# Scattered gates interleaved with the fetched tile's units and rows on GpSimd, six row buffers, one-hot blocks of 8 tokens

## What was changed

GpSimd scatters only the first five heads (80 gates) ahead of the first tile's units; the other 48 gates follow one by one, each behind a unit and a row. The rows have six buffers in place of three. The row additions are asked for from key 5 on, not 18, and end by key 114, not 118. The one-hot blocks hold 8 tokens, so there are twice as many, of half the size. During the sweep, ScalarE takes its pieces of the choice two steps earlier. GpSimd waits for all rows of the first tile before it fetches the first three of the second one.

```diff
@@ -1021,13 +1021,13 @@
 COMBINE_BANKS = (5, 6, 0, 1)
 HALF_TILES = [(half, t) for t in range(TT) for half in range(2)]
 ROWS, UNITS = 8, 8
-FIRST_ROWS = 3
+FIRST_ROWS = 6
 
 
 ADDED, FIRST, BUILT, SECOND = 0, 1, 2, 3
 TILES = (2, 0, 3, 1)
 TA = P
-HOT = 16
+HOT = 8
 BLOCKS = P // HOT
 BATCH = 4
 
@@ -1056,7 +1056,8 @@
 SWEEP_BUFFERS = 3
 USED = 16
 CHOSEN_EARLY = 1 + (TT - 1) * CHOICE_PIECES + CHOICE_STEPS
-FIRST_ADD, LAST_ADD = 18, 118
+FIRST_ADD, LAST_ADD = 5, 114
+SCATTERED_FIRST = 5
 
 EARLY = (N_KEYS - 12, N_KEYS - 10, N_KEYS - 8, N_KEYS - 7, N_KEYS - 6, N_KEYS - 5, N_KEYS - 4, N_KEYS - 3)
 
@@ -1065,8 +1066,9 @@
     return 1 if j < 6 or j % 2 == 0 else 0
 
 
-def pieces_in_sweep(q):
-    return CHOSEN_EARLY * (q + 1) // SWEEPS - CHOSEN_EARLY * q // SWEEPS
+def pieces_by(q, lead=0):
+
+    return CHOSEN_EARLY * min(max(q + 1 + lead, 0), SWEEPS) // SWEEPS if q >= 0 else 0
 
 
 def sweep_buffer(q):
@@ -1139,8 +1141,9 @@
         self.hot2 = region.tensor("hot2", rows, F16)
         self.weighed = [region.tensor(f"hot2_parts{i}", [P, HOT // TWO, 2, N_KEYS, TWO], F16) for i in range(2)]
         hot_end = region.at
-        self.first_row = [region.tensor("first_row0", [P, D], F32)]
-        small_at = region.at
+        self.first_row = [region.tensor(f"first_row{i}", [P, D], F32) for i in range(FIRST_ROWS - 2)]
+        small_at = self.u_raw_at - 3136
+        assert region.at <= small_at
         self.first_xn = Region(nc, hot_end).tensor("first_xn", [P, KT, P], F32)
 
         stream_end = keep.stream_at + WeightStream.BYTES
@@ -1154,7 +1157,7 @@
         self.u_high = [streaming.tensor(f"u_high{i}", [P, KT, P], F32R) for i in range(U_PAIRS)]
         self.u_low = [streaming.tensor(f"u_low{i}", [P, KT, P], F32R) for i in range(U_PAIRS)]
         self.hidden = [streaming.tensor(f"hidden{i}", [P, TU], F32) for i in range(OUTS)]
-        self.first_row += [streaming.tensor(f"first_row{i}", [P, D], F32) for i in range(1, FIRST_ROWS)]
+        self.first_row += [streaming.tensor(f"first_row{i}", [P, D], F32) for i in range(FIRST_ROWS - 2, FIRST_ROWS)]
         assert streaming.at <= stream_end
 
         region = Region(nc, self.scores_at)
@@ -1451,23 +1454,17 @@
     pool.engine.tensor_tensor(p.first_xn[:, :, :], high, low, ALU.add).then_inc(s.first_joined, 1)
 
 
-def add_gates(m, p):
+def gates_and_first_rows(m, p):
     pool, s = m.pool, m.s
     gates = m.dram["gates"].rearrange("a j t -> (a j t)").rearrange("(n a) -> n a", a=1)
-    pool.wait_ge(s.gates_cleared, 16 * CLEARINGS)
-    pool.wait_ge(s.gates_placed, 1)
-    for head in range(PEER_HEADS):
-        if head:
-            pool.wait_ge(s.gates_added, 16 * PEER_TOPK * head)
-        for i in range(head * PEER_TOPK, (head + 1) * PEER_TOPK):
-            pool.engine.indirect_dma_start(gates, bass.IndirectOffsetOnAxis(p.slot_place[ADDED][:, i:i + 1], 0), p.slot_gate[ADDED][:, i:i + 1], None,
-                                           compute_op=ALU.add).then_inc(s.gates_added, 16)
-
-
-def first_rows_pool(m, p):
-    pool, s = m.pool, m.s
     units = m.dram["first_units"].rearrange("t j a -> (t j a)").rearrange("(n a) -> n a", a=1)
     values = m.dram["peer_v"].rearrange("a b d -> (a b) d")
+
+    def add_gate(i):
+        if i % PEER_TOPK == 0 and i:
+            pool.wait_ge(s.gates_added, 16 * i)
+        pool.engine.indirect_dma_start(gates, bass.IndirectOffsetOnAxis(p.slot_place[ADDED][:, i:i + 1], 0), p.slot_gate[ADDED][:, i:i + 1], None,
+                                       compute_op=ALU.add).then_inc(s.gates_added, 16)
 
     def fetch_unit(i):
         n = i // UNITS
@@ -1482,6 +1479,11 @@
         pool.engine.indirect_dma_start(p.first_row[i % FIRST_ROWS][:, :], None, values,
                                        bass.IndirectOffsetOnAxis(p.first_places[:, i:i + 1], 0)).then_inc(s.rows_arrived[ROWS - FIRST_ROWS + i % FIRST_ROWS], 16)
 
+    pool.wait_ge(s.gates_cleared, 16 * CLEARINGS)
+    pool.wait_ge(s.gates_placed, 1)
+    scattered = SCATTERED_FIRST * PEER_TOPK
+    for i in range(scattered):
+        add_gate(i)
     pool.wait_ge(s.gates_placed, 2)
     pool.wait_ge(s.sweep_summed, SWEEPS)
     for i in range(2):
@@ -1492,6 +1494,9 @@
         if i + UNITS < HK:
             fetch_unit(i + UNITS)
         fetch_row(i)
+        if scattered < HK:
+            add_gate(scattered)
+            scattered += 1
 
 
 
@@ -1637,7 +1642,7 @@
             step = pe.engine.matmul(out, p.first_xn[:, k, :], p.sweep[at][:, :, k, :], start=k == 0, stop=k == KT - 1)
         step.then_inc(s.sweep_summed, 1)
         m.bank_freed[b] = (s.sweep_out, q + 1)
-        for _ in range(BATCH * pieces_in_sweep(q)):
+        for _ in range(BATCH * (pieces_by(q) - pieces_by(q - 1))):
             next(background, None)
 
 
@@ -1651,7 +1656,7 @@
             act.wait_ge(s.sweep_stored[q % 2], USED + 16 * (q // 2))
         act.engine.activation(p.sweep_units[q % 2][:, :, :], m.bank[EARLY_BANKS[q % 4]][:, :].rearrange("p (j a) -> p j a", j=KEYS_AT_ONCE),
                               ACT.Gelu).then_inc(s.sweep_out, 1)
-        for _ in range(pieces_in_sweep(q)):
+        for _ in range(pieces_by(q, 2) - pieces_by(q - 1, 2)):
             next(background, None)
 
 
@@ -1856,6 +1861,7 @@
 
     pool.wait_ge(s.gates_stored, 16 * STORES)
     pool.wait_ge(s.gates_built, P // TWO)
+    pool.wait_ge(s.rows_added, HK)
     for i in range(3):
         fetch_row(i)
     pool.wait_ge(s.hidden_summed, N_KEYS)
@@ -3121,8 +3127,7 @@
     vector_program(m, keep, b, p, w)
     clear_gates(m, b)
     join_first(m, p)
-    add_gates(m, p)
-    first_rows_pool(m, p)
+    gates_and_first_rows(m, p)
     combine_pool(m, p)
     two_pool(m, w)
```

## The computation

```python
def peer(xn, wq, subkeys, u, v):
    ...
        e = i1 * N_KEYS + i2                      # 8 heads x 16 experts for each token
        g = jax.nn.softmax(c_top, axis=-1)
        ue = jnp.take(u, e, axis=0)
        ve = jnp.take(v, e, axis=0)
        act = jax.nn.gelu(jnp.einsum('thkd,td->thk', ue, xb).astype(jnp.float32), approximate=False)
        return jnp.einsum('thk,thkd->td', (g * act).astype(xb.dtype), ve)
```

## The kernel as it stood

| | |
|---|---|
| time, median of 3 runs | 2042.73 us (2042.24 to 2052.4) |
| the profiled execution, its time / span | 2054.4 us / 2053.1 us |
| busy, share of the span: TensorE, VectorE, GpSimd, ScalarE | 92%, 65%, 46%, 35% |
| chain that ended last: GpSimd, gates scattered (L1463) | 10% |
| chain that ended last: DMA of fetched first rows | 3% |
| GpSimd gates (L1463), x128 | 217.6 us busy, 1700 ns each |
| GpSimd units (L1476), x128 | 156.7 us busy, 1225 ns each |
| GpSimd rows (L1482), x128 | 167.7 us busy, 1310 ns each |
| VectorE row additions (L1753), x128 | 164.5 us busy, 106.4 us idle ahead of them |

### Profiler output for the unedited kernel

One profiled execution on the slowest core, in us unless ns is written; L12 is line 12 of the kernel. 1 busy time (PEld: TensorE's weight loads), 2 busy tenths in 40 slices (PEclk: granted clock), 3 DMA queues, 4 the chain that ended last, 5 costly groups with the idle time before them and its releaser, 6 DMA issues.

```text
span 2053.1 us, 23883 instructions
## 1 busy us (share of the span) xinstructions
PE 1884.6 (92%) x8871; PEld 1527.0 (74%) x8871; DVE 1333.9 (65%) x2330; ACT 723.0 (35%) x1089; POOL 935.7 (46%) x708
## 2 busy tenths in 40 slices
PE   8999999999999329999999998888888889999999
PEld 6777888644469329999999996666667669787787
DVE  3454442777984028787766656888888895695344
ACT  4345432111123104444333343333333334635452
POOL 1000000037678777787666616777778720540000
PEclk9999999999999769999999999999999999999999
DMA  6521231799987439999999998999999962232122
GB/s 240 171 93 52 72 103 62 275 343 344 346 259 171 75 97 311 313 308 308 304 354 390 351 354 270 381 391 375 371 376 380 394 259 83 73 92 72 42 93 82
DMA packets 203427, 483.99 MB, mean 236 GB/s; under 512 B 46896, under 2 KB 82224, under 8 KB 193840
## 3 DMA queue, kind: packets, MB, share of 16 engines
q1 hardware_dynamic: 132304, 327.37, 45.7%
q0 software_dynamic: 65792, 142.84, 21.2%
q10 hardware_dynamic: 5216, 12.26, 1.6%
HBM read 429.89 MB, written 52.49 MB: 235 GB/s over the span
## 4 chain that ended last, share of the span: by engine, by line
PE 54%; DMA 12%; DVE 11%; POOL 11%; issue 8%; ACT 3%; SPq 0%; DVEq 0%; ACTq 0%; POOLq 0%
PE bank L1690 17%; POOL gates_scratch L1463 10%; PE bank L332 10%; PE bank L334 9%; PE bank L333 9%; DVE x L1973 5%; DMA hidden_in<-hidden_scratch 5%; DMA first_row<-in_peer_v,first_places 3%; PE bank L1637 2%; DMA gates_scratch<-slot_gate,slot_place 2%; DVE v_low L1962 2%; DMA v_raw<-in_peer_v 1%; DVE x L1753 1%; ACT w_high L1915 1%; PE bank L2388 1%
## 5 line engine op out<-in xcount | busy, mean ns | idle before, releaser
L1690 PE MATMUL bank<-xn_high,u_high 128*128 128x384 f32 x1024 | 348.0, 340 | 74.2 <-DVE u_low L1741 74.1
L1690 PE MATMUL bank<-xn_low,u_high 128*128 128x384 f32 x1024 | 358.1, 350 | 0.4 <-issue 0.4
L1690 PE MATMUL bank<-xn_high,u_low 128*128 128x384 f32 x1024 | 346.7, 339 | 0.3 <-issue 0.3
L1463 POOL DMA_INDIRECT gates_scratch<-slot_gate,slot_place x128 | 217.6, 1700 | 151.6 <-DVE slot_place L1416 76.0
L332 PE MATMUL bank<-v_high,w_high 128*128 128x512 f32 x512 | 214.8, 420 | 68.8 <-DVE v_low L1962 60.9
L325 DVE TENSOR_TENSOR weights_low<-weights_raw,weights_high 128x1024 fp32r<-128x1024 f32 (+1 forms) x105 | 127.7, 1217 | 228.6 <-ACT weights_high L314 228.5
L1690 PEld LDWEIGHTS bank<-xn_high,u_high 128*128 128x128 f32 x1024 | 193.5, 189 | 76.1 <-DVE u_low L1741 75.5
L1753 DVE SCALAR_TENSOR_TENSOR x<-first_row,first_unit,x 128x1024 f32<-128x1024 f32 x128 | 164.5, 1285 | 106.4 <-DMA first_row<-in_peer_v,first_places 87.0
L1637 PE MATMUL bank<-u_sweep,first_xn 128*128 128x512 f32 x512 | 220.1, 592 | 0.0
L1482 POOL DMA_INDIRECT first_row<-in_peer_v,first_places x128 | 167.7, 1310 | 92.8 <-DVE x L1753 62.1
L333 PE MATMUL bank<-v_low,w_high 128*128 128x512 f32 x512 | 210.0, 410 | 0.0
(11 more groups left out here) (354 smaller groups left out, 3550.0 us busy)
## 6 DMA issues: line engine op xcount, KB each, us to landing
u_sweep<-in_peer_u SPq DMA_DIRECT2D x128, 512.0 KB
u_raw<-in_peer_u SPq DMA_DIRECT2D x128, 512.0 KB
v_raw<-in_peer_v SPq DMA_DIRECT2D x64, 1024.0 KB
weights_raw<-in_w_in SPq DMA_DIRECT2D x62, 512.0 KB
hidden_scratch<-hidden SPq DMA_DIRECT2D x128, 128.0 KB
hidden_in<-hidden_scratch SPq DMA_DIRECT2D x32, 512.0 KB
gates_scratch<-nothing POOLq DMA_DIRECT2D x16, 512.0 KB, 2.9
weights_raw<-in_w_out SPq DMA_DIRECT2D x16, 512.0 KB
```

What stands on the lines that cost most here:

```text
L1463: pool.engine.indirect_dma_start(gates, bass.IndirectOffsetOnAxis(p.slot_place[ADDED][:, i:i + 1], 0), p.slot_gate[ADDED][:, i:i + 1], Non ...
L1690: step = pe.engine.matmul(m.bank[b][:, 0:TU], left[:, k, :], right[:, k, P:T], start=(done == 0), stop=(done == 3 * KT - 1))
```

## Timing with the edit

The kernel needs nearly the same time, 0.33% more.

The changed kernel takes 2055.63 us (median of 20 runs, 2047.72 to 2064.60) against 2050.01 us for the kernel before in as many runs. The ratio is 1.0033, 95% interval 1.0019 to 1.0047: slower by 5.6 us between the medians and about 7 us by the ratio, where 2032 us was forecast. (The 2042.73 us known ahead of the prediction were the median of three runs.) One of the twenty runs of before, of 2398.08 us, stands apart from all others and does not move the median. The profiled execution of the changed kernel took 2064.6 us with a span of 2063.3 us. It is the slowest of its twenty runs, and 10 us above the profiled one of before, so differences of times read from the two traces can be some microseconds larger than those of the medians.

A forecast was written before the change was run, and what follows sets the result against it. TensorE was taken to bound the hidden stage except for one stall, with GpSimd setting the pace after the change. The stage would end near 1228 us, not 1237: 9 us gained, 10 to 11 with the earlier start, giving 2032 us, range 2016 to 2050.

The forecast's parts named there:

- The stall comes back in small pieces: Hidden stage: TensorE loses some 20 us at the first row, then another 50 us or so in small waits.
- the old stall of 69 us: Kernel before, key 18: VectorE idles 71.25 us for the first row while GpSimd scatters all gates; TensorE loses 68.6 us.
- The pace of the interleaved stretch: GpSimd's alternating units, rows and gates: about 3 us for unit and row, about 2 a gate, estimated 4.9 us a row.
- Where row 48 and key 48 stood: Hidden stage: first row in at about 650 us, forty-eight rows done near 880 us, with additions then at key 45.
- the forecast's paces: TensorE from key 48 at about 880 us: 28 keys at 4.5 us, then 52 at 4.17 us, reaching 1223 us.
- its 5 us for crowded DMA: End of the hidden stage: about 5 us added for DMA already at 351 GB/s, moving the end from 1223 to about 1228.
- a forecast gain of 9 us on the stage: Hidden stage ends at about 1228 us where it ended at 1237 before; 10 to 11 us gained with the earlier start.
- The earlier start: GpSimd turns to the units at about 634 us, perhaps some microseconds sooner through ScalarE's earlier pieces; gain 10 to 11, not 9.
- Six buffers and small one-hot blocks: Row fetches and VectorE: fewer late row waits remain, no size given; halved blocks add a few microseconds off the path.
- The way to slower that was named: Interleaved stretch: triple takes 5.5 us, TensorE's clock drops in gaps, stage ends near 1255, kernel 2060 us; slower overall 0.19.

## Looking back

### Why the prediction was wrong

**What settles the outcome.** The change made the kernel 0.33% slower because it asks for the first tile's rows from key 5 on, while GpSimd still has 48 gates to scatter among them. With the asking put back to keys 18 to 118, and all else as changed, the kernel took 2030.0 us in place of 2055.6: that one line costs 25.6 us (24 us by the ratios to the kernel before), and without it the change would have been faster than before, with a ratio of 0.9916. GpSimd works in one queue, and it was solid with work from 636 to 885 us. The 48th row went out at 881 us and the last gate at 882; in none of the six kernels did the 48th row go out sooner (881 to 908 us). What counts is how many keys VectorE may pass by then: it stands at key 45 if the rows are asked for from key 5, and ten keys later, at a cost of 13 us on GpSimd's side, if from key 18. In steps, as ratios to the kernel before: ScalarE's lead, six buffers and small blocks led to 0.9959, asking at key 5 on top of them to 1.0189, and the interleaving back to 1.0033. The interleaving does help, but by less than the early asking costs.

**The stall comes back in small pieces: right.** The prediction said that GpSimd would set the pace, and that most of the old stall of 69 us would come back spread out. TensorE's waits for the split went from 74.1 us in 3 to 56.6 us in 22, and its matmuls ran partly at the lower clock: the interleaved stretch lost 74 us (249 us for what takes 175 elsewhere). The prediction also had VectorE at key 45 when 48 rows are in, as it was. It never weighed asking later, though its own sum holds the reason to: the keys that VectorE has passed by 880 us.

**The pace of the interleaved stretch: undersized.** The step that failed was the sum of 4.9 us for a unit, a row and a gate. It measured 5.20 us from row to row over 47 rows, 0.3 us more for each, 14 us in all. The gate was the part sized too low. Its mean was 1.96 us, 2.26 with the 0.3 us behind it, where 2 us were allowed; unit and row together took 2.88 us, where 3 were allowed. (These two allowances add up to 5.0 us, and the prediction put 4.9.) One wait of 2.2 us is on top. In the kernel before a gate took 1.55 us while VectorE stood still; why it is longer beside a busy VectorE no run here shows.

**Where row 48 and key 48 stood: two errors that nearly cancel.** The prediction had the first row in at 650 us, the 48th near 880, TensorE at the start of key 48 at that same time, and the end of the stage at 1228. In the profiled run VectorE added the first row at 640.8 us, 9 us sooner, and the 48th at 886.3, 6 us later: measured from addition to addition the slower pace cost 15 us, and the earlier start gave 9 back. That the 48th row went out at 881 us, almost as forecast, is luck. The rest of the 15 us by which the stage ended late (1243 us) came behind that row. VectorE's addition and split took 2.5 us, which the prediction put at nothing. Then TensorE went through key 48 partly at the lower clock, so that ScalarE wrote it 7.7 us after its start, some 3 us more than the forecast's 4.5. From there to the end it took 346.7 us, where the forecast's paces and its 5 us for crowded DMA give 343.3. The start of key 48, and TensorE's share and clock (0.64) around it:

```profile
888.72 0.69 PE L1695 MATMUL bank<-xn_high,u_high 128*128 128x384 f32 x1 [5.28 <-DVE u_low L1746]
...
888.00:897.00 9.00, 8.28 (x33) 7.30 (x34) 7.78 (x11) 1.42 (x4) 7.17 (x7) 0.64 0.71 234
```

These terms turned a forecast gain of 9 us on the stage into a loss of 7 in the traces. The gain was the small difference of two long sums, and an error of 0.3 us a row was larger than it. The range, 2016 to 2050 us, did not allow for that. It was also set around a median of 2042.7 us of three runs of before, which became 2050.0 us in twenty.

**The earlier start: right in direction, worth more than said.** The gates start at 433.3 us, not 443.5, as ScalarE does the exponentials two sweep steps earlier (at 419.0 us, not 429.3). The prediction put 1 to 2 us on it. Put into the kernel before alone, it took this to 2041.6 us, against 2047.0: 5.4 us by the medians, 8 us by the ratio of 0.9962. The rest of the change took this away and more.

**Six buffers and small one-hot blocks: no gain to see.** The prediction expected fewer late row waits, without a number of its own for them. They did go: with the lead alone VectorE waited 74.3 us for rows, with six buffers and small blocks as well 9.4 us (all gates first, asked at key 18 in both). But the two kernels end the stage within 1 us of each other, and their ratios to before are 0.9962 and 0.9959. Those waits lay in VectorE's slack: TensorE waited 62.0 us and 61.9 us for the splits. Which of the two parts, buffers or blocks, did what was not tried apart.

**The way to slower that was named: partly what happened.** It was a triple of 5.5 us and a clock that falls in the repeated gaps, for 2060 us. The triple was 5.2 us, and the granted clock was 0.89 in the mean from 636 to 885 us, so it stood at 1.2 GHz for about 22% of the stretch. The clock did not set the time inside that stretch, as GpSimd had no wait for VectorE in it, and the kernel asked late (keys 18 to 118) has nearly the same mean clock, 0.90, from 680 to 900 us, and is 25.6 us faster. Only at its end, in key 48, did the lower clock add some 3 us.

### What to carry to other kernels

Interleaving two streams on an engine that is already solid moves no work off it: write down how far the consumer may run by the time that the engine has issued a given number of items, and try asking for the first item later, as far as the buffers and the end of the stage allow. Here only keys 5 and 18 were tried; where the best key lies is open. Where an in-order engine both feeds the matmuls and consumes gathered rows, each row asked for too early holds the matmuls back, and little of that time comes back later: the changed kernel was 13 us behind the one before at key 48 and still 7 us behind at the end of the stage. When a forecast gain is the small difference of two long sums, size each repeated term from the rows of the busiest stretch before giving a range.

### What was not expected of the hardware

TensorE's granted clock did not stay up through many short waits, and most of what that cost did not show in the time. In the stretch of 249 us that holds 18 of the changed kernel's 22 waits for the split, none over 9.0 us, the mean granted clock was 0.89. In the kernel before, with one stall of 68.6 us in the same stretch, it was 0.86, and it fell there while TensorE stood still (0.60 from 676 to 748 us), so the small gaps did not lower the mean clock further than the one stall had. The Trainium skill, "TensorE: Matmul & The Clock Gate", section "HAM oscillation — how this bites in real kernels", describes the clock being throttled again and again when matmul groups are separated by waits, and prices it at half the slow time. The trace agrees on the fall of the clock. By that price the slow 22% of the stretch would be about 27 us, an estimate from the skill's factor. The rows come near it on TensorE's side: of the 74 us by which the stretch is longer than at full pace, TensorE stood still for 51.4 (249 less 197.56 busy), and the other 23 are slower matmuls. Yet inside the stretch the kernel's time did not pay them: matmuls at half clock filled what would otherwise have been waiting, since GpSimd set the pace.

Rows that arrive in time do not help once something else is as late. With six buffers and small one-hot blocks the waits for rows fell from 74.3 to 9.4 us, while VectorE's waits for ScalarE's split grew from 64.7 to 132.5 us, and ScalarE waited as long as before for the blocks of u (60.7 and 57.5 us). The stage ended within 1 us in both. The lines are VectorE's waits from 598 to 1245 us, first with the lead alone:

```profile
DVE x L1757 <- DMA first_row<-in_peer_v,first_places: 74.3, 49, 4.2
DVE u_low L1745 <- ACT u_high L1716: 64.7, 37, 5.2
```

and then with lead, six buffers and small blocks, all gates first and asked at key 18:

```profile
DVE u_low L1746 <- ACT u_high L1717: 132.5, 92, 5.3
DVE x L1758 <- DMA first_row<-in_peer_v,first_places: 9.4, 5, 4.3
```
